# A ring of weight chunks with seven and nine slots instead of four and six, in room taken from the dynamic DMA reserve

### Which function is being tuned?

```python
def second_block(x, ...):
    h = x
    for layer in range(DEPTH):                     # DEPTH = 2
        y = mixer_ab(h, ...) if layer % 2 == 0 else mixer_c(h, ...)
        h = layer_norm_2(DEEPNORM_ALPHA * h + y, ...)
        y = hier_moe(h, ...)                       # 16 experts, top k inside the best of 4 groups
        h = layer_norm_2(DEEPNORM_ALPHA * h + y, ...)
    return h

def hier_moe(x, wr_g, br_g, wr_e, br_e, w_gate, w_up, w_down):
    ...
    h = jax.nn.silu(xc @ wg) * (xc @ wu)
    h = (h.reshape(-1, N_EXPERTS, EXPERT_HIDDEN) * gc[..., None]).reshape(-1, N_EXPERTS * EXPERT_HIDDEN)
    return h @ wd
```

### Which lines change?

The count of routed chunks is taken modulo one stage's number of chunks, so that each expert stage begins at place 0. The number of slots also stands in `limit`, `place` and the number of arrival semaphores. The region's size stays the same.

```diff
--- before.py
+++ after.py
@@ -51,8 +51,8 @@
 
 
 CHUNK = 1024
-RING = 4
-ROUTED_RING = 6
+RING = 7
+ROUTED_RING = 9
 SPLIT = 4
 FH = FT // 2
 
@@ -273,7 +273,7 @@
         n = len(self.slot)
         slot = n % RING
         if routed:
-            m = len(self.routed) % ROUTED_RING
+            m = len(self.routed) % (NEXP * EXPERT_CHUNKS) % ROUTED_RING
             slot = m if m >= RING else (len(self.slot) - len(self.routed) + m) % RING
             self.routed[n] = routed
         before = self.last.get(slot)
@@ -389,7 +389,7 @@
         RT = sb("RT", 120)
         ST = sb("ST", 64)
         RC = ST[:, 24:]
-        size = 212000 // 4 - ((RING + 2 * SPLIT) * CHUNK + 5 * KT * T + 8 * TP + NPAR + KEPT + 16 * 256 + 2 * TP + 264 + 120 + 64)
+        size = (212000 + 3 * 4 * CHUNK) // 4 - ((RING + 2 * SPLIT) * CHUNK + 5 * KT * T + 8 * TP + NPAR + KEPT + 16 * 256 + 2 * TP + 264 + 120 + 64)
         with ExitStack() as phase:
             MIX = sb("MIX", KT, T, stack=phase)
             GATE1 = sb("GATE1", KT, T, stack=phase)
@@ -2700,7 +2700,7 @@
         "consts": constants(),
         "x": np.ascontiguousarray(tokens.T.reshape(KT, 128, T).transpose(1, 0, 2)),
     }
-    nc = bacc.Bacc("TRN2", target_bir_lowering=False, num_devices=1)
+    nc = bacc.Bacc("TRN2", target_bir_lowering=False, num_devices=1, dynamic_dma_scratch_size=2048)
     aps = {k: nc.dram_tensor(f"in_{k}", a.shape, _mybir.dt.from_np(a.dtype), kind="ExternalInput").ap() for k, a in arrays.items()}
     out = nc.dram_tensor("out", (128, KT, SEQ), F32, kind="ExternalOutput").ap()
     scratch = nc.dram_tensor("bias_by_distance", (HEADS, 384), F32, kind="Internal").ap()
```

### Where does the old version spend its time?

The page is one execution under the profiler, slowest core; times in us unless marked ns, Lnnn a source line. Parts: engine busy times, 40 slices in busy tenths (PEclk is TensorE's granted clock), DMA queues, the critical chain, the costliest instruction groups (busy, mean ns, idle before and its releaser), DMA issues.

```text
span 2308.5 us, 38417 instructions
## 1 busy us (share of the span) xinstructions
PE 2183.9 (95%) x14566; PEld 1886.6 (82%) x14566; DVE 1534.1 (66%) x2386; ACT 1187.6 (51%) x1640; POOL 328.5 (14%) x205
## 2 busy tenths in 40 slices
PE   7999999999999999999999789999989988999997
PEld 6987668999898766999975678888879577888786
DVE  6966357656796456766543677888775258788876
ACT  4552643443464363434333366766654446666665
POOL 4744300110565220101000000000000000000000
PEclk9999889999999989999999989999999998999999
DMA  4531314555443222555532147988845414798884
GB/s 176 168 108 65 105 33 144 180 183 170 155 157 101 69 87 74 200 175 183 176 100 90 47 166 255 319 298 299 298 153 183 155 46 165 247 314 302 305 296 142
DMA packets 110103, 397.49 MB, mean 172 GB/s; under 512 B 12120, under 2 KB 14304, under 8 KB 109792
## 3 DMA queue, kind: packets, MB, share of 16 engines
q1 hardware_dynamic: 108864, 393.98, 50.9%
q10 hardware_dynamic: 1056, 1.06, 0.2%
HBM read 393.93 MB, written 1.06 MB: 171 GB/s over the span
## 4 chain that ended last, share of the span: by engine, by line
PE 72%; DVE 19%; ACT 4%; issue 2%; DMA 1%; POOL 1%; SPq 0%; DVEq 0%; ACTq 0%; POOLq 0%
PE psum L565 71%; DVE psum L1758 5%; DVE W_LO L1746 3%; DMA ring<-in_weights 1%; DVE region L1754 1%; PE psum L573 1%; ACT W_HI L1271 1%; DVE region L1751 1%; POOL W_LO L2519 1%; DVE SQ L1751 1%; ACT SQ L1276 1%; ACT region L1276 1%; DVE HN L1758 1%; DVE RS L1783 0%; ACT region L1280 0%
## 5 line engine op out<-in xcount | busy, mean ns | idle before, releaser
L1271 ACT ACTIVATE W_HI<-ring 128x1024 fp32r<-128x1024 f32 x519 | 550.9, 1061 | 365.4 <-PE psum L565 254.9
L1746 DVE TENSOR_TENSOR W_LO<-ring,W_HI 128x1024 fp32r<-128x1024 f32 x435 | 533.0, 1225 | 224.2 <-ACT W_HI L1271 213.5
L2519 POOL TENSOR_TENSOR W_LO<-ring,W_HI 128x1024 fp32r<-128x1024 f32 x84 | 206.3, 2456 | 250.1 <-ACT W_HI L1271 248.9
L565 PE MATMUL psum<-X_HI,W_HI 128*128 128x256 f32 x808 | 232.3, 288 | 9.1 <-DVE W_LO L1746 7.5
L565 PE MATMUL psum<-X_LO,W_HI 128*128 128x256 f32 x808 | 227.6, 282 | 0.0
L565 PE MATMUL psum<-X_HI,W_LO 128*128 128x256 f32 x808 | 227.4, 281 | 0.0
L565 PE MATMUL psum<-HN_HI,W_HI 128*128 128x272 f32 (+1 forms) x672 | 202.9, 302 | 2.7 <-POOL W_LO L2519 2.7
L1280 ACT ACTIVATE region<-psum 128x272 f32<-128x272 f32 (+10 forms) x223 | 89.2, 400 | 212.7 <-PE psum L565 190.3
L565 PE MATMUL psum<-HN_HI,W_LO 128*128 128x272 f32 (+1 forms) x672 | 197.9, 295 | 0.0
L1746 DVE TENSOR_TENSOR W_LO<-SQ,W_HI 128x1024 fp32r<-128x1024 f32 x128 | 156.8, 1225 | 37.2 <-ACT W_HI L1271 33.2
L565 PE MATMUL psum<-HN_LO,W_HI 128*128 128x272 f32 (+1 forms) x588 | 173.2, 295 | 0.0
(11 more groups left out here) (347 smaller groups left out, 4969.5 us busy)
## 6 DMA issues: line engine op xcount, KB each, us to landing
ring<-in_weights SPq DMA_DIRECT2D x616, 512.0 KB, 4.3
SQ<-in_weights SPq DMA_DIRECT2D x128, 512.0 KB, 4.9
XT<-in_x SPq DMA_DIRECT2D x1, 1088.0 KB, 5.1
SQ<-bias_by_distance ACTq DMA_DIRECT2D x1, 1024.0 KB, 11.5
out<-XT SPq DMA_DIRECT2D x8, 128.0 KB, 1.9
CST<-in_consts SPq DMA_DIRECT2D x1, 890.5 KB, 6.8
PAR<-in_params SPq DMA_DIRECT2D x1, 572.0 KB, 7.8
GATE<-in_consts SPq DMA_DIRECT2D x1, 192.0 KB, 6.8
```

The lines of the kernel that those rows point to most:

```text
L565: ins = nc.tensor.matmul(dst, w, x, start=start, stop=stop, skip_group_check=True)
L1271: lane(nc.scalar.activation(W_HI[:, s % SPLIT, :], ring_slot(n), ACT.Copy), split_hi)
L1746: lane(nc.vector.tensor_tensor(W_LO[:, s % SPLIT, :], ring_slot(n), W_HI[:, s % SPLIT, :].bitcast(F32), ALU.subtract), split_lo)
L2519: lane(nc.gpsimd.tensor_tensor(W_LO[:, s % SPLIT, :], ring_slot(n), W_HI[:, s % SPLIT, :].bitcast(F32), ALU.subtract), split_pool)
```

### How long did it take before?

| | before |
|---|---|
| time, median of 3 | 2301.72 us (2293.61 to 2302.58) |
| span of the profiled execution | 2308.5 us |
| busy: PE, DVE, ACT, POOL | 95%, 66%, 51%, 14% |
| loaded | 393.93 MB, 171 GB/s over the span |
| 1400 to 1600 us (expert stage): PE, DVE, ACT busy | 192.28, 167.29, 133.88 us |
| 1400 to 1600 us: DMA share, rate | 0.87, 299 GB/s |
| split of one chunk: ACT W_HI, DVE W_LO, POOL W_LO | 1061, 1225, 2456 ns |

### What happened to the run time?

The kernel now needs 0.85% more time.

The changed kernel takes 2321.28 us, median of 4 runs (2315.29 to 2322.18), beside 2301.78 us of the kernel before. The ratio is 1.0085, with a 95% interval of 1.0061 to 1.0109. It became slower by 0.85%, 19.5 us. Run again later beside other kernels, it took 2320.5 us (4 runs, ratio 1.0075, 1.0045 to 1.0104).

What follows compares the result with a forecast made beforehand. The prediction took TensorE, busy for 95% of the span, to bound the kernel. It summed 7 us from four stretches and 4 us from the expert stages to 11 us, 2302 to 2291 us, with a range of 2277 to 2303.

Steps and rivals of the forecast that it cites:

- A deeper ring saves 11 us: Ring that SyncE loads ahead into: more slots save 7 us in four stretches and 4 us in the expert stages.
- four stretches with late loads: Around ring loads in the chain that ended last: TensorE stands still 11.1 us together, 7 us of it counted as removed.
- ScalarE's wait for loads is mostly hidden.: ScalarE waited 102.4 us for loads, but TensorE only 22.8 us for VectorE's low halves.
- The expert stages give 4 us.: Expert stages: nine slots in place of six smooth part of TensorE's 7.7 us idle in 200; 4 us over two stages.
- The order is a tail risk, some 1 us in some twenty places.: ScalarE's and VectorE's queues: earlier splits could hold evictions 1.06 and 1.23 us, about 2318 us; chance of slower by over 0.5%: 0.07.
- A smaller reserve costs nothing.: Smaller room for dynamic DMAs should cost nothing, as no row shows a load issued by GpSimd; argued, not measured.

### Why was the prediction wrong?

**The main cause.** The time rose from 2302 to 2321 us because four low halves (the subtraction of a split), two in each of the two recurrences, moved forward in GpSimd's queue, in front of GpSimd's own work for the recurrence. GpSimd took its queue in order: the trace shows it idle for 14.8 us, until 209 us, on a copy that ScalarE had not made, while its own next instruction could have run from about 197 us, when TensorE was done with the tile. VectorE then waited 9.4 and 5.7 us for GpSimd, and TensorE 6.5 us for VectorE. With only these four instructions put back behind GpSimd's own work, the other queues left as changed, the kernel took 2299.1 us, no slower than before (ratio 0.9993, 0.9977 to 1.0009), beside 2320.5 us of the changed kernel on the same chip. No other instruction differs between the two. With seven and nine slots, the order of before and only the splits of the recurrence early, it took 2307.9 us beside 2290.5 us without them. So the new slots gained 11 us, and the order that came with them lost 30 us, 17 to 21 us of it by these early low halves.

**"A deeper ring saves 11 us", 7 in four stretches with late loads and 4 in the expert stages.** This step was right as a statement on the slots. With seven and nine slots and the queues in the order of before, the kernel took 2290.5 us, ratio 0.9954 (0.9923 to 0.9985), and the forecast was 2291. That the sum met it so closely is in part luck: the interval allows 3.5 to 18 us, and the terms did not all come in. TensorE's idle time fell from 124.6 us (120.4 in a profile of the same kernel with the smaller reserve) to 116.9 us, which is 4 to 8 us, with 4.8 us of it in TensorE's waits for VectorE's tile MIX (5.4 to 0.6 us), in two of the four stretches. The rest would be clock or spread. The changed kernel doesn't have even this gain: with its new order the wait for MIX is 4.5 us.

**"ScalarE's wait for loads is mostly hidden."** Right. It fell from 102.4 to 43.8 us in the changed kernel, and TensorE's wait for the low halves stayed, 22.8 and 23.5 us.

**"The expert stages give 4 us."** Not seen. TensorE's wait for low halves between 1400 and about 1700 us is 7.6 us in the profiles of both kernels, and in the second expert stage, from about 1960 us, it is 7.6 us in both as well. Nine slots changed nothing there.

**"The order is a tail risk, some 1 us in some twenty places."** This is the step that failed, by weight and by place. The sum had no term for the order; it cost 30 us (2320.5 us beside 2290.5 us with the order of before). The possibility was named, with 2318 us for its time, but only 7% of the chances went to slower. That 2318 us lies so near the measured time is luck, since most of the loss has another cause than the one priced. The number of slots stands in the bound that places the splits, so that they had to move; it should have been the first thing to work out, since the change rewrites three engines' queues. The price had been looked for in ScalarE's and VectorE's splits ahead of evictions (1.06 and 1.23 us each). One such place is real: at the start two more copies stand in front of ScalarE's own first work, and TensorE's first matmul starts at 18.23 instead of 15.44 us. But most of the price lay in GpSimd's queue, where a low half takes 2475 ns on average and first waits for ScalarE. The chain of waits before had shown the place: in the recurrence VectorE, ScalarE and TensorE take turns in it, and GpSimd was only one block, 7 us, ahead of them. The Trainium skill, page "GPSIMD Engine Reference", section "Engine selection", calls GpSimd about twice slower for elementwise work with two inputs; the trace agrees, 2475 ns beside VectorE's 1225 ns. But the wait for the copy, 14.8 us at the head of the queue, was far longer than the work.

**"A smaller reserve costs nothing."** Right: the kernel before with the reserve alone cut took 2304.6 us, ratio 0.9994 (0.9969 to 1.0019).

**Where the 19.5 us lie.** Only part of it is standing still: 8.5 us beside the kernel before, 12.7 us beside the same kernel with the smaller reserve. Span less TensorE's busy time in the profiles: 116.9 us with the order of before, 127.7 with the early splits in the recurrence alone, 122.6 with the new order everywhere else alone, 133.1 and 133.4 in the two profiles of the changed kernel, 122.0 with GpSimd's four put back. So the early splits cost 10.5 to 11.4 us of idle time with either order around them, and the new order elsewhere 5.4 to 5.7 us; the two add up. The rest is longer busy time of the same matmuls, which goes with the clock. The median granted clock was 0.973 with the order of before and 0.9685 with the early splits in the recurrence alone; it was 0.971 with GpSimd's four put back and 0.9655 in the changed kernel, each over 4 to 10 runs (0.970 in the kernel before). In the profiles the clock can be seen to fall at the stall. In all three with the early low halves it went to the level of 1.2 GHz at 217 or 218 us, while TensorE stood waiting for VectorE (0.51 from 218 to 232 us in the changed kernel); in the kernel before it was 0.98 from 218 to 226 us and fell only then, when the recurrence was almost over (0.53 from 226 to 240 us). In two of the three the later fall came on top: from 160 to 250 us the granted clock was 0.84 and 0.86, beside 0.92 with the order of before; in the third it was 0.92. In the second layer the clock of the changed kernel was 0.51 from 778 to 792 us, and that of the kernel before 1.00 up to 789 us, with a fall behind it too. TensorE's busy time, for the same matmuls, is 2186.0 and 2194.6 us in the changed kernel and 2167.6 us with GpSimd's four put back, but that last profile is of the fastest of its ten runs, so this difference is too large. So a stall in the recurrence is paid as idle time and, it seems, again as a lower clock: the early splits alone cost 10.8 us of idle time and 17.4 us of time. That the stall makes the clock fall is read from where it fell; no run shows it singly.

**What stays open.** The two parts of the order cost 17.4 and 6.2 us alone, and 30 us together (2290.5 to 2320.5). The idle time is additive, so the 6 us too many must be clock or the spread between sets of runs; no run separates these. The other 5.5 us of idle time, of the order outside the recurrence, can be placed from the waits but were not tried singly: TensorE's start is 2.8 us later behind two more copies of ScalarE, and its wait for MIX is 4.5 us, beside 0.6 us with seven slots and the order of before.

### What carries over to other kernels?

When a size also stands in the rule that orders instructions, a change of it is two changes: build one with the old order, and compare the queues before trusting a sum made from waits. Work that is done ahead of need must stand behind an engine's own work on the critical chain, on the slowest engine above all; what it costs there is its duration and the wait for its input. Here the deeper buffer removed 59 us of waits of an engine that is not the bottleneck (102.4 to 43.8 us), and the bottleneck's own stayed: judge a buffer by the waits of the engine that bounds the kernel.

### What did the runs show of the hardware?

VectorE and GpSimd were slower side by side. The same GpSimd instruction on 128x1024 values took 2.94 us at 193.85 us in the kernel before, where VectorE was at work, and 1.95 us at 211.71 us in the changed one, where VectorE stood waiting for it. VectorE's clamp of these values took 1.69 us at 205.93 us, beside a GpSimd instruction, and 0.69 us at 215.53 us, with GpSimd idle. Both clamps in the kernel before, at 198.06 and 205.93 us, end 0.55 us after the GpSimd instruction that they overlap (199.02 and 207.07 us); so the clamp looks held up until GpSimd is done, and not merely slower. A stall that takes the two out of overlap gives part of its length back.

Executions of one kernel spread by about 1%, and the spread goes with the clock: of 31 runs of the kernel before the fastest took 2289.5 us at a granted clock of 0.975, the slowest 2311.9 us at 0.966.
